# No barrier between the Hyena stage and the attention stage: the shared key part is rotated early and copied by transfers

**Trace summary.** One profiled execution on the slowest core, in us unless ns is written; L12 is line 12 of the kernel. 1 busy time (PEld: TensorE's weight loads), 2 busy tenths in 40 slices (PEclk: granted clock), 3 DMA queues, 4 the chain that ended last, 5 costly groups with the idle time before them and its releaser, 6 DMA issues.

```text
span 577.8 us, 7693 instructions; the slowest of 8 cores (572.6 to 577.8 us)
## 1 busy us (share of the span) xinstructions
PE 468.8 (81%) x2689; PEld 294.7 (51%) x2689; DVE 280.7 (49%) x592; ACT 161.8 (28%) x252; POOL 166.0 (29%) x241
## 2 busy tenths in 40 slices
PE   0378889977999875977878867889989996599994
PEld 0236667865687522444765425458768672233331
DVE  3458684176345534242788891177282683300102
ACT  3433633251432444422745202012011010210110
POOL 0000007882000008821827881651330600000000
PEclk9989999997999788889889996789989997989998
DMA  8993649641932031355052994266999299999992
GB/s 226 331 334 131 196 146 197 89 94 30 272 81 79 6 118 36 97 195 165 2 126 95 304 319 152 81 211 198 313 335 335 84 304 274 350 335 327 322 384 78
DMA packets 39298, 111.99 MB, mean 194 GB/s; under 512 B 2457, under 2 KB 13465, under 8 KB 35932
## 3 DMA queue, kind: packets, MB, share of 16 engines
q1 hardware_dynamic: 35168, 102.64, 55.2%
q10 hardware_dynamic: 4092, 8.86, 6.5%
HBM read 109.66 MB, written 0.26 MB: 190 GB/s over the span
## 4 chain that ended last, share of the span: by engine, by line
PE 49%; DVE 23%; DMA 12%; issue 5%; ACT 4%; POOLq 2%; POOL 2%; ACTq 1%; DVEq 1%; SPq 0%
PE PS L553 13%; PE PS L909 6%; DMA plain<-in_ada_w 4%; PE PS L546 3%; DMA plain<-in_ffn_w_down 3%; PE PS L547 3%; PE PS L548 3%; DMA xc<-in_xc 3%; DVE sz L1650 2%; DVE PS L1650 2%; DVE wlo L1653 1%; PE PS L954 1%; PE PS L852 1%; PE PS L868 1%; PE PS L789 1%
## 5 line engine op out<-in xcount | busy, mean ns | idle before, releaser
L553 PE MATMUL PS<-late_plain,mT 128*64 128x512 f32 (+1 forms) x184 | 38.6, 578 | 0.8 <-ACTq L1598 0.8
L546 PE MATMUL PS<-h_hi,whi 128*128 128x512 f32 x80 | 34.1, 427 | 2.6 <-DVE wlo L1653 2.6
L1653 DVE TENSOR_TENSOR wlo<-raw,whi 128x1024 fp32r<-128x1024 f32 (+1 forms) x14 | 17.5, 1249 | 38.1 <-ACT whi L1209 37.5
L547 PE MATMUL PS<-h_lo,whi 128*128 128x512 f32 x80 | 33.2, 415 | 0.0
L548 PE MATMUL PS<-h_hi,wlo 128*128 128x512 f32 x80 | 32.9, 411 | 0.0
L909 PE MATMUL PS<-tw,fw 128*128 128x256 f32 x128 | 31.1, 395 | 1.9 <-POOLq L2380 1.8
L909 PE MATMUL PS<-vtok,fw 128*128 128x256 f32 x128 | 30.3, 387 | 0.0
L2375 POOL TENSOR_TENSOR sd<-tw 128x512 f32<-128x512 f32 x8 | 10.1, 1268 | 68.2 <-DVEq L2103 67.9
L909 PEld LDWEIGHTS PS<-tw,fw 128*128 128x128 f32 x128 | 24.5, 196 | 8.8 <-POOLq L2380 3.7
L1650 DVE TENSOR_TENSOR tw<-PS,plain 128x512 f32<-128x512 f32 x16 | 11.1, 692 | 34.2 <-PE PS L1036 33.9
L2238 POOL TENSOR_TENSOR lpr<-lt 128x288 f32<-128x288 f32 x1 | 1.2, 1242 | 89.1 <-DVE ho L1783 89.1
(11 more groups left out here) (376 smaller groups left out, 1069.1 us busy)
## 6 DMA issues: line engine op xcount, KB each, us to landing
plain<-in_ada_w SPq DMA_DIRECT2D x16, 1024.0 KB, 14.8
plain<-in_w_in SPq DMA_DIRECT2D x15, 1024.0 KB, 9.8
late_plain<-in_ffn_w_gu SPq DMA_DIRECT2D x13, 1024.0 KB, 20.6
plain<-in_ada_first SPq DMA_DIRECT2D x8, 1024.0 KB, 20.7
late_plain<-in_ffn_w_down SPq DMA_DIRECT2D x8, 1024.0 KB, 23.0
raw<-in_w_in SPq DMA_DIRECT2D x12, 512.0 KB, 6.4
late_plain<-in_ffn_w_gu SPq DMA_DIRECT2D x6, 768.0 KB, 19.5
plain<-in_window SPq DMA_DIRECT2D x4, 1024.0 KB, 9.8
```

Source lines behind the costliest of these rows:

```text
L546: pe.matmul(o, w[0], x[0], start=first, stop=False)
L547: pe.matmul(o, w[0], x[1], start=False, stop=False)
L553: ins = pe.matmul(PS[half(hf), 512 * b:512 * b + n], x, w[hf], start=first, stop=last)
L1653: return after().tensor_tensor(o, x, hi_.bitcast(F32), ALU.subtract)
```

**Old kernel.**

| | us |
| --- | --- |
| measured, median of 3 runs (581.54 to 584.5) | 582.23 |
| the profiled execution's own time | 579.56 |
| its span, slowest core (cores: 572.6 to 577.8) | 577.8 |
| TensorE busy, of the span | 468.8 (81%) |
| VectorE busy | 280.7 (49%) |
| ScalarE busy | 161.8 (28%) |
| GpSimd busy | 166.0 (29%) |
| the barrier's release on TensorE, in the slowest core's trace | 215.88 |

**Computes.**

```python
def mla_keys_values(z, kv_norm, w_ukv, rope):
    kv = (rmsnorm(z[..., OFF_CKV:OFF_KR], kv_norm) @ w_ukv).reshape(b, n, MLA_HEADS, MLA_NOPE + MLA_V)
    k_rope = z[..., OFF_KR:OFF_S5]                 # one 32-wide part, shared by all 8 heads
    if rope is not None:
        k_rope = apply_rope(k_rope, *rope)         # latent tokens only
    k = jnp.concatenate([kv[..., :MLA_NOPE],
        jnp.broadcast_to(k_rope[:, :, None, :], (b, n, MLA_HEADS, MLA_ROPE))], axis=-1)
    return k, kv[..., MLA_NOPE:]

def attend(q, k, v):
    s = jnp.einsum('bqhd,bkhd->bhqk', q, k) * ((MLA_NOPE + MLA_ROPE) ** -0.5)
    return jnp.einsum('bhqk,bkhd->bqhd', jax.nn.softmax(s, axis=-1), v)

def reference(...):          # one layer; 512 latent tokens x, 256 context tokens ctx, D_MODEL 1024
    zx = modulate(rmsnorm(x, norm_mix), ...) @ w_in          # columns: cq, ckv, k_rope, s5, hyena, gates
    zc = modulate(rmsnorm(ctx, norm_mix), ...) @ w_in[:, :OFF_HY]
    a_x = attend(mla_queries(zx), keys and values of [ctx, x])
    s_x = s5_glu(s5 scan of zx started from the context's final states)
    e_x = hyena_mixer(zx, hyena_filters(...))                # hidden layers of the filter use sin
    x = x + mx[2] * merge_branches(zx, (a_x, s_x, e_x), branches, w_out)
    x = x + mx[5] * swiglu(modulate(rmsnorm(x, norm_ffn), ...), ffn_w_gu, ffn_w_down)
    return rmsnorm(x, final_norm)
```

**Change tried.** The barrier behind the Hyena stage is taken out, with the waits of GpSimd on it; later barriers keep their work under lower numbers. The swap product of the shared key part (`rope_swap`) runs in the turn of `hyena_in(6)`, and VectorE rotates that part in the same turn, with the cosine and sine loaded in two transfers; the result stays in `krA`. Four transfers put it into the key tiles, in place of four ScalarE copies. The second key pair goes to banks 4 and 5 (`key_bank`), the turned queries to bank 6. The weight `ukv` is loaded one turn earlier, the split of the last Hyena weight group comes ahead of a sine on ScalarE, and the copies of the filter's hidden rows go from VectorE to GpSimd. Left out below: the removed `krope` and `krs` tiles, new semaphores, and the renumbered barriers.

```diff
@@ -209,6 +209,8 @@
         qnT = r("qnT", [P, 2, TO])
         qF = r("qF", [P, NPAIR, QK])
         qr = [r(f"qr{i}", [P, NPAIR, ROPE // 2]) for i in range(3)]
+        ksin = r("ksin", [ROPE, KEYS])
+        kcos = Region(merged_at + 2 * K, merged_at + 5 * K)("kcos", [ROPE, KEYS])
         qT = Region(merged_at, merged_at + 2 * K)("qT", [QK, NPAIR, P])
         vf = [tmp[2], kvsq[:, 0:T]] + 3 * [tmp[2], gates[:, 1, :]]
...
@@ -491,6 +490,10 @@
...
+        def key_bank(p):
+
+            return 4 if p == 1 else 0
+
...
@@ -776,9 +779,9 @@
             def q_turned():
                 pe.wait_ge(s["qrot"], 1)
-                open_(4, "qT")
+                open_(6, "qT")
                 for p in range(NPAIR):
-                    ins = pe.transpose(bank(4, P, p * P)[0:QK], qF[:, p, :], ident)
+                    ins = pe.transpose(bank(6, P, p * P)[0:QK], qF[:, p, :], ident)
                 close(ins, "q", "qT")
             def values(t0, t1):
...
@@ -789,6 +792,45 @@
...
+            def rope_swap():
+                pe.wait_ge(s["krA"], 2)
+                for part, (k0, n, _, _) in enumerate(streams):
+                    open_(2 + part, ("swap", part))
+                    close(pe.matmul(bank(2 + part, n)[0:ROPE], const("SWAP", ROPE), krA[:, k0:k0 + n], start=True, stop=True),
+                          "att", ("swap", part))
+
+            def keys(p):
+
+                for part, (k0, n, _, _) in enumerate(streams):
+                    open_(key_bank(p) + part, ("k", p, part))
+                    for j in range(2):
+                        o = 512 * (key_bank(p) + part)
+                        ins = pe.matmul(PS[half(j), o:o + n],
+                                        ukv[:, (2 * p + j) * P:(2 * p + j) * P + NOPE], kvT[:, k0:k0 + n],
+                                        start=True, stop=True)
+                    close(ins, "att", ("k", p, part))
+
...
@@ -807,57 +849,20 @@
                 to_tokens(n - 1)
                 if n in (3, 4):
                     chunk_order(8 * (n - 3), 8 * (n - 2))
+                if n == 6:
+                    rope_swap()
                 if n in (5, 6):
                     filter_layer(n - 5)
-                if n == 7:
-                    values(0, 3)
-                    q_rows()
-                    values(3, KT)
+            values(0, 3)
+            q_rows()
+            keys(0)
+            values(3, KT)
             to_tokens(7)
+            keys(1)
             q_turned()
-            phase_end(1)
-
-            def s5_outputs(part):
-
-                pe.wait_ge(ld["s5out"], 16)
-                for hf in range(2):
-                    open_(6 + hf, ("ct", part, hf))
-                    for j in range(4):
-                        ins = pe.transpose(bank(6 + hf, P, j * P)[0:ST], cld[:, part, 4 * hf + j, :], ident)
-                    close(ins, "s5", ("ct", part, hf))
-
-
-            pe.wait_ge(s["krA"], 2)
-            for part, (k0, n, _, _) in enumerate(streams):
-                open_(6 + part, ("swap", part))
-                close(pe.matmul(bank(6 + part, n)[0:ROPE], const("SWAP", ROPE), krA[:, k0:k0 + n], start=True, stop=True),
-                      "att", ("swap", part))
-            def keys(p):
-
-                for part, (k0, n, _, _) in enumerate(streams):
-                    open_(part, ("k", p, part))
-                    for j in range(2):
-                        ins = pe.matmul(PS[half(j), 512 * part:512 * part + n],
-                                        ukv[:, (2 * p + j) * P:(2 * p + j) * P + NOPE], kvT[:, k0:k0 + n],
-                                        start=True, stop=True)
-                    close(ins, "att", ("k", p, part))
-
-            def scores(p):
-                b = 2 + 2 * (p % 2)
-                wait(pe, taken["k", p, 0])
-                wait(pe, taken["k", p, 1])
-                for part, (k0, n, _, _) in enumerate(streams):
-                    open_(b + part, ("s", p, part))
-                    for j in range(2):
-                        ins = pe.matmul(PS[half(j), 512 * (b + part):512 * (b + part) + n], qT[:, p, half(j)],
-                                        kT2[p % 2][j][:, k0:k0 + n], start=True, stop=True)
-                    close(ins, "att", ("s", p, part))
-
-            keys(0)
-            keys(1)
             s5_outputs(0)
             pe.wait_ge(s["qT"], 1)
-            pe.wait_ge(s["krT"], 4)
+            pe.wait_ge(ld["krT"], 16 * 4)
             def second_gate(i):
 
                 c, w = plain_chunk()
...
@@ -1324,6 +1329,13 @@
                     wait(act, taken["v", t])
                     act.drain().then_inc(s["V"], 1)
+            def keys_even(p):
+                for part, (k0, n) in enumerate(((0, T), (T, TC))):
+                    wait(act, ends["k", p, part])
+                    if p >= 2 and part == 0:
+                        wait(act, ends["s", p - 2, 1])
+                    copy(kT2[p % 2][0][0:NOPE, k0:k0 + n], bank(key_bank(p) + part, n)[half(0)]).then_inc(s["kTa"], 1)
+
             for n in range(8):
                 split_to(begin["hyin"] + n + 1)
                 wait(act, ends[("hz", n)])
...
@@ -1331,6 +1343,8 @@
                     wait(act, ends[("ht", n - 2)])
                 after().activation(tmp[n % 2][:, :], bank(n % 2), ACT.Identity, scale=vc2[:, 12 + n:13 + n],
                                    bias=vc1[:, VOFF["hy_conv_b"] + n:VOFF["hy_conv_b"] + n + 1]).then_inc(s["zc"], 1)
+                if n == 5:
+                    load(ukv[:, :], a["mla_w_ukv"], "ukv")
                 if n == 1:
                     act.wait_ge(ld["uch"], 16 * KT)
                     copy(uch2[:, :, :, :], uch[:, :, :].rearrange("c s (g m) -> c g s m", g=G)).then_inc(s["uch2"], 1)
...
@@ -1350,39 +1364,36 @@
                     load(w12[0:33, 0, :], a["hy_f_w1"], "hyp")
                     load(w12[:, 1, :], a["hy_f_w2"], "hyp")
                     load(zpos[:, :], a["zpos"], "hyp")
+                    load(kcos[:, :], a["krope"][:, 0], "krope")
+                    load(ksin[:, :], a["krope"][:, 1], "krope")
+                if n == 5:
+                    split_to(begin["hyin"] + 7)
                 if n in (5, 6):
                     act.wait_ge(s["hya"], n - 4)
                     after().activation((hid1, hrnd)[n - 5][:, :], harg[:, :], ACT.Sin).then_inc(s["hid"], 1)
                 if n == 5:
                     act.wait_ge(s["var"], 3)
                     after().activation(rs[0:TO, 1, 2, 0:1], rs[0:TO, 1, 1, 0:1], ACT.Sqrt).then_inc(s["sqrt"], 1)
-                if n == 6:
-                    load(ukv[:, :], a["mla_w_ukv"], "ukv")
                 if n == 7:
-                    load(krope[:, :, :], a["krope"], "krope")
+                    load(cld[:, :, :, :], a["s5_c"], "s5out")
+                    act.wait_ge(s["krs"], 1)
+                    for pair in kT2:
+                        for t in pair:
+                            load(t[NOPE:QK, :], krA[:, :], "krT")
                     values_out(0, 3)
                     wait(act, ends["qF"])
                     copy(qF[:, :, :].rearrange("p a d -> p (a d)"), bank(5, NPAIR * QK)).then_inc(bank_free[5], 1)
                     wait(act, taken["qF"])
                     act.drain().then_inc(s["qF"], 1)
+                    keys_even(0)
                     values_out(3, KT)
             tokens_out(7)
+            keys_even(1)
             wait(act, ends["qT"])
             act.wait_ge(s["pm"], 1)
-            copy(qT[:, :, :].rearrange("p a d -> p (a d)"), bank(4)[0:QK]).then_inc(bank_free[4], 1)
+            copy(qT[:, :, :].rearrange("p a d -> p (a d)"), bank(6)[0:QK]).then_inc(bank_free[6], 1)
             wait(act, taken["qT"])
             act.drain().then_inc(s["qT"], 1)
-            phase_end(1)
-
-            load(cld[:, :, :, :], a["s5_c"], "s5out")
-
-
-            def keys_even(p):
-                for part, (k0, n) in enumerate(((0, T), (T, TC))):
-                    wait(act, ends["k", p, part])
-                    if p >= 2 and part == 0:
-                        wait(act, ends["s", p - 2, 1])
-                    copy(kT2[p % 2][0][0:NOPE, k0:k0 + n], bank(part, n)[half(0)]).then_inc(s["kTa"], 1)
             def outputs_in(part):
                 act.wait_ge(s["cbd0"], 1)
...
@@ -1881,6 +1886,16 @@
                     wait(dve, taken[("hid", i)])
                     reduce_angle(harg[:, :], hrnd[:, :])
                     dve.drain().then_inc(s["hya"], 1)
+                if n == 6:
+                    dve.wait_ge(ld["krope"], 16 * 2)
+                    wait(dve, ends["swap", 0])
+                    wait(dve, ends["swap", 1])
+                    turned = bank(2, KEYS)[0:ROPE]
+                    tt(krA[:, :], krA[:, :], kcos[:, :], ALU.mult)
+                    link(tt(turned, turned, ksin[:, :], ALU.mult))
+                    tt(krA[:, :], krA[:, :], turned, ALU.add).then_inc(s["krs"], 1)
+                    dve.drain().then_inc(bank_free[2], 1)
```

(66 more changed lines are left out.)

**Forecast.** The prediction took the kernel to be bound by a chain of waits between TensorE, VectorE and ScalarE. It summed 7.5 us behind the query product and 2 us ahead of it to 9.5 us, forecasting 572.9 us, range 568.5 to 578.5.

**After the run.** Change in run time: -2.8%.

The changed kernel takes 565.27 us (median of 4 runs, 564.21 to 567.5) against 582.24 us (581.54 to 584.5): ratio 0.9723, 95% interval 0.9693 to 0.9752, so it is about 17 us faster. The profiled execution of after took 564.7 us, its slowest core 562.9 us; before it was 579.56 and 577.8 us.

The account below looks back on a forecast made before the run.

Parts of the forecast that it names:

- TensorE's own work of 10.3 us should nearly fill the stretch, so that some 7.5 us go: From query product's end to first scores, 18.1 us: barrier, ScalarE copies and bank wait leave the path, saving 7.5 us.
- the low clock: Slower case: earlier products fall at the 1.2 GHz clock (0.58 and 0.66 granted nearby), gain becomes waits, 586 us.
- A gain of only 2 us ahead of the query product: Ahead of the query product: earlier split and weight load remove waits, rotation on VectorE stands against them; 2 us gain.
- The early split: Ahead of the last Hyena product: the earlier split removes most of the 2.65 us wait.
- about 5 us of VectorE for the rotation: Between last filter angles and last Hyena convolution: three steps of at most 1.7 us, against about 3 us of idle.
- the two banks that the rotation holds: At the values: the early rotation holds banks 2 and 3, which the values need; no size given.
- The later stages move forward nearly whole: Behind the scores: later stages keep nearly the whole gain, since transfers have room until the feed-forward part.
- The four transfers: Rotated key part into key tiles: small transfers, should have landed long before the scores; no size given.
- GpSimd starts some 2 us later: GpSimd starts some 2 us later and gets the filter copies, but its input matrices end well ahead of use.
- The strongest way to a slower kernel: Rotation delays last convolution by 5 us, ScalarE's value copies wait, clock falls: 586 us; slower by over 0.5%: chance 0.04.

**Why the prediction was right in direction and too small in size.**

I forecast 572.9 us with a range of 568.5 to 578.5; 565.27 us came, below the range. The kernel got faster, as forecast, but by 17 us and not by 9.

The main cause of the gain is a row of steps that stood one behind the other between the query product and the first attention scores and no longer does. On the median core that stretch, from start to start, fell from 19.9 to 10.1 us. Undone one after the other in the changed kernel, the first scores came 2.5 us later with the four copies of the rotated key part back on ScalarE, 2.5 us later again with the rotation and the second key pair back behind the queries, and 3.7 us later again with the second key pair back in the banks of the first. The rest, 3.0 us, was not undone on top of these; the early split of the last Hyena weight group (2.4 us when undone alone) and the barrier (0.5 us when put back alone) add up to it.

Two steps of the prediction failed: the size of the stretch between the queries and the scores, and the clock behind it, which had no term.

- *TensorE's own work of 10.3 us should nearly fill the stretch, so that some 7.5 us go:* this is the first term that was mis-sized: 9.8 us went. I took each key pair at 2.1 us and the S5 transposes at 1.92 us from rows that were themselves slowed: the granted clock was 0.76 there (222 to 229 us), and the first key pair of the same trace, at 1.00, had taken 1.51 us. Now they take 1.5 and 1.04 us, and the stretch on core 3, from the end of the query product, holds 8.6 us in all, one idle time of 0.96 us included.
- *No term for the time behind the start of the scores* is the second and plainer miss. I carried only waits forward and not the clock that those waits had cost. The first sixteen score products took 4.50 us before and take 2.80 us now, and the attention stage gains 2.3 us on top of the earlier start, nearly all of it before the second scores. That most of this is the clock is shown by the kernel with the ScalarE copies back: an idle time of 2.70 us returned ahead of the scores, they took 4.50 us again, and the time from the first to the second scores grew by 1.7 us (14.8 to 16.5). The kernel before with its idle times filled by useless products took away no wait, and its scores took 4.07 us on the median core and 2.80 us on one; it won 2.0 us in the attention stage (time 579.93 us against 581.4 to 583.4), but 1.3 us of that in a later place, where the changed kernel still runs slow. I had named the low clock only as a danger to the forecast, although the windows of before, with 0.58 and 0.66 granted, showed it as a price already paid.
- *A gain of only 2 us ahead of the query product* held as a number: the query product starts 1.8 us earlier. The early split does take away a wait of 2.65 us, and the early rotation does take part of the gain: with swap and rotation back behind the queries, the query product came 1.5 us earlier still. But the way it costs was only half right, and the size is in part luck. I counted about 5 us of VectorE for the rotation, three steps of at most 1.7 us, less 3 us of idle there. The 1.70 us of the row I read were measured beside GpSimd's two-input products. Now the rotation takes 3.0 us, 0.95 a step, and fits almost whole into VectorE's wait of 2.94 us for ScalarE, so that the last convolution starts only 0.55 us later for it on core 3. The larger part of the 1.5 us is the wait of the values, 4.04 us, for the two banks that the rotation holds, which I had named without a price.
- *The later stages move forward nearly whole:* this was right: 13.9 us are won at the start of the S5 stage and 14.7 at the end of the median core. The four transfers landed about 4 us after issue and 8 us ahead of their use, as said, though their issue takes 2.5 us of ScalarE's queue.
- *"GpSimd starts some 2 us later"* was not so: on core 3 it starts 26.3 us after the seventh Hyena product and started 26.9 us after it before. Its input matrices end at 249.2 us, 6 us ahead of the S5 stage (255.4 us), so nothing came of it.
- The strongest way to a slower kernel, the rotation delaying the last convolution with new waits behind it, exists in small: 1.5 us at the query product, paid back more than twice behind it.

The sum now reads 1.8 + 9.8 + 2.3 + 0.8 = 14.7 us per core. The medians of the times differ by 17.0 us, the two profiled executions by 14.9 (579.56 and 564.7 us): the profiled run of before was about 2 us faster than the runs that were timed. Where those last 2 us lie stays open, and so does most of the 2.7 us of the run with the barrier back, of which the trace up to the S5 stage shows 0.2 and the end of the median core 1.6.

**What to carry to other kernels.**

Durations read from a stretch full of waits are durations at the clock that those waits leave; before they go into a sum for a stretch without waits, find the same instruction in a busy stretch. When idle time ahead of TensorE work is taken away, count the work behind it a second time, at the other clock. Here the barrier was not the price itself: put back alone it cost 0.5 us of the 11.6 at the first scores (and between 1 and 3 us of the whole time, not cleanly told from noise), and the copies, the rotation, the late split and the shared banks cost the rest.

**What the runs showed of the hardware.**

- The same sixteen score products took 2.80 us where the longest idle time of TensorE between the queries and the scores was 0.96 us (after) or 1.41 us (with the barrier back), and 4.42, 4.50 and 5.39 us right behind idle times of 1.80, 2.70 and 2.41 us (core 3 of the filled kernel, of the one with the copies, of the one with one pair of banks). But the last idle time alone does not decide: behind 1.79 us core 7 of the filled kernel took 2.80 us, and behind 4.5 us the kernel with the late rotation took 4.50 to 5.39 us, no more than behind 2.4 or 2.7 us. Here an idle time of 2 to 3 us cost up to nearly as much again in the work behind it.
- VectorE and GpSimd slow each other when VectorE reads two inputs in SBUF. The kernel before rotated while GpSimd worked on two-input products, and the timelines of core 3 show both sides, VectorE first:
```profile
218.40 1.41 DVE L1650 TENSOR_TENSOR krA<-krA,krope 32x768 f32<-32x768 f32 x1
```
```profile
217.94 1.06 POOL L2238 TENSOR_TENSOR t5g<-lpr,bbr 128x512 f32<-128x512 f32 x1 [0.26 <-issue]
219.15 1.58 POOL L2238 TENSOR_TENSOR t5g<-lpi,bbi 128x512 f32<-128x512 f32 x1
220.88 1.79 POOL L2238 TENSOR_TENSOR pmr<-t5g,t5g 128x512 f32<-128x512 f32 x1
222.81 1.06 POOL L2238 TENSOR_TENSOR t5g<-lpr,bbi 128x512 f32<-128x512 f32 x1
```
  The multiply took 1.41 us there and 0.95 us with GpSimd idle, and the addition behind it 1.70 us; GpSimd's product took 1.58 us beside it and 1.06 us otherwise. With one of VectorE's inputs in PSUM nothing was slower: the last step of the late rotation (core 3, VectorE first, then GpSimd) took its 0.94 us and GpSimd beside it its 1.06 us.
```profile
217.59 0.94 DVE L1654 TENSOR_TENSOR krA<-krA,PS 32x768 f32<-32x768 f32 x1
```
```profile
217.40 1.06 POOL L2238 TENSOR_TENSOR t5g<-lpr,bbr 128x512 f32<-128x512 f32 x1
```
  The Trainium skill, "GPSIMD Engine Reference", section Specifications, says that GpSimd shares its SBUF interfaces with VectorE, with contention when VectorE reads two SBUF inputs. The traces agree: 1.41 us with two inputs in SBUF, 0.94 us with one in PSUM.
- Issuing each of the four transfers of the rotated part took ScalarE's queue 0.60 us (32 partitions of 768 numbers), while the issue of the S5 output weights in the same turn took 0.35 us.
